# The even layer's output product: from two matmuls of 416 and 208 columns per step with two sums, to three matmuls of 208 columns with one sum

## The chip, the cores and the metric

The kernel runs on the eight cores of one Trainium2 chip, one program for all, each core with its own slice of the sequence as data. Cores 0 to 3 sit on one die and cores 4 to 7 on the other. The metric is the device time of the slowest core, in microseconds (us). TensorE (PE in the profile) multiplies, VectorE (DVE) and ScalarE (ACT) work elementwise, GpSimd (POOL) helps, and SyncE (SP) issues most of the transfers.

## What is computed

The reference is a trunk of two residual layers over 1024 frames and 16 meta tokens of width 1024, in float32. The even layer runs a stick-breaking attention and a diagonal state-space model side by side, concatenates their gated outputs and multiplies them by one matrix; the odd layer is a sliding-window attention:

```python
def _even_layer(h, ...):
    ...
    return jnp.concatenate([y_sb, y_ssm], axis=-1) @ w_out      # 1024 x 1024

for layer in range(DEPTH):          # DEPTH = 2
    if layer % 2 == 0:
        h = h + _even_layer(h, ...)
    else:
        h = h + _odd_layer(h, ...)
return h[:, N_META:]
```

The change touches the product with `w_out` and the `h +` in front of the even layer.

## The kernel before

Each core works on the 208 positions (`NQ`) that its own 128 outputs need: 64 of halo, 128 of its own, 16 meta tokens. Values lie transposed, features on the 128 partitions and positions along the free dimension. A weight matrix is cut into tiles of 128 output features; a tile has 8 blocks (`KD`) of 128 input features.

**Precision by splitting.** Weights and inputs are float32, but TensorE is fed a rounded kind (`fp32r`), so each operand is split into a rounded part and its rest: `round_tile` (L209, on ScalarE) writes `w_hi`, and `rest_tile` (L216) writes `w_lo` = raw - `w_hi`, on VectorE for most of the tiles here. A product takes three of the four combinations: hi x hi, hi x lo, lo x hi. `tile_product` (L230), used for the input projections of the even layer, issues them as three matmuls into the same columns. The first group of the q columns there has the same 208 columns as the product studied here.

**The odd stage.** The function `odd_stage` begins with the even layer's output product, since the layer after it consumes the result at once. Its work is:

- eight products `("eo", t)`, t = 0 to 7, one for each tile of `w_out`. Before the change, each of the 8 steps k of a product issues one matmul over both halves of the split mix, `mhi` and `mlo` (2 x 208 = 416 columns, L1681), with the rounded weights, and one of 208 columns with the rest of the weights (L1683), which adds onto the first half of the 416. So PSUM holds two partial results side by side.
- the residual sum on VectorE, step t of a loop over the eight products: `h1[t]` plus the first half (L1998), plus the second half (L1999), then the bank is given back, and `x1` = `h1` times the odd layer's norm weights (L2001).
- in the same loop, still on VectorE and in this order: the rest of the split of `x1[t-1]` (`x1_rest`, L1990), and the rest of a weight tile (`rest_to`, L216), three tiles ahead: step 1 makes that of `eo4`, step 4 that of `eo7`, step 5 that of `ok` and step 6 that of `ov`. Steps 0 and 1 differ from the others: `bias(0)` stands ahead of the loop and `bias(1)` behind step 1 (L1979, L1983).
- on ScalarE, once bank t is given back: the squares of `h1[t]` (L1824), the rounding of `x1[t]` (L1826) and of weight tiles (L209). GpSimd adds the squares (L1936).
- the first product of the odd layer, `("okv", 0)` (L1655 on TensorE, in the order of rows: 24 matmuls of 256 columns). It needs the tiles `ok` and `ov` whole. `("okv", 1)` follows, and behind it ScalarE may round the next pair of tiles.

**Order.** Every engine runs its instructions in the order in which they are written; semaphores tie them. The ring of PSUM banks has six places, so product t may run up to six ahead of the sum. Product t waits for its tile's rest (`wait_tile`), which from `eo4` on is made inside VectorE's loop. SyncE sends a tile's raw weights once VectorE has made the rest of the tile that was in that place (`send_tiles`, L195).

Of the kernel before, what the change touches and what calls it, by code (L numbers as in the profile page):

```python
# [21 lines left out]
ALU = mybir.AluOpType  # L22
# [9 lines left out]
KD = D // P  # L32
# [15 lines left out]
NQ = WIN + META  # L48
# [170 lines left out]
def wait_tile(m, pe, i):  # L219
    pe.wait_ge(*lo_done(m, i))  # L220
# [1270 lines left out]
def odd_stage(nc, m, a, area):  # L1491
# [12 lines left out]
    def cols(name, k, n, dt=F32):  # L1504
        return area.take(name, k * n, dt).rearrange("p (k n) -> p k n", k=k)
# [3 lines left out]
    both = split_mix[:, 0:2 * 8 * NQ].rearrange("p (j k n) -> p j k n", j=2, k=8)  # L1509
    mhi, mlo = both[:, 0], both[:, 1]  # L1510
    pt_hi, pt_lo = ([split_mix[:, 2 * BANK * (2 * j + i):2 * BANK * (2 * j + i + 1)].rearrange("p (b n) -> p b n", b=2)
                     for i in range(2)] for j in range(2))
    h1, x1 = cols("h1", 8, NQ), cols("x1", 8, NQ)
# [42 lines left out]
    ring = m.ring(m.banks[0:6], plan)  # L1556
# [45 lines left out]
    def lo_by(k):  # L1602

        return "dve"
# [17 lines left out]
    with nc.Block() as block:  # L1622
# [11 lines left out]
        def _(pe):  # L1634
            def sum_squares():

                pe.wait_ge(sq_added, KD - 1)
                nc.tensor.matmul(acc[:, 0:NQ], m.ones, sq1[:, 0, :], start=True, stop=True).then_inc(ms_done, 1)

            def turn_roots():  # L1640

                pe.wait_ge(rs_done, 1)
                for j, c in enumerate(BLOCKS + (OC,)):
                    last = nc.tensor.matmul(acc[0:c.stop - c.start, NQ + j:NQ + j + 1], rs1[:, c], m.ident[:, 0:1],
                                            start=True, stop=True, skip_group_check=True)
                last.then_inc(rs_moved, 1)

            def row_product(out, name, i, hi, lo, c, ks, first, before=None):

                t, whi, wlo = pair_of(name, i)  # L1650
                for k in ks:
                    if before:
                        before(k)
                    for j, (x, w) in enumerate(((hi, whi), (hi, wlo), (lo, whi))):
                        last = nc.tensor.matmul(out, x[:, k, c], w[:, :, k, :], start=(first and k == ks[0] and j == 0),  # L1655
                                                stop=(k == KD - 1 and j == 2), skip_group_check=True)
                return last

            def wait_pair(name, i):
                t = pair_of(name, i)[0]  # L1660
                wait_tile(m, pe, t)
                wait_tile(m, pe, t + 1)

            def pair_out(bank, r=P):
                return bank[0:r, 0:PW].rearrange("p (s n) -> p s n", s=2)

            def before_window(key):
                n = index[key]
                ring.wait_free(pe, n)
                b = ring.bank(n)  # L1670
                if key[0] == "eo":
                    t = key[1]
                    wait_tile(m, pe, TILE[f"eo{t}"])


                    whi, wlo = m.split[m.split_of[TILE[f"eo{t}"]]]
                    for k in range(KD):
                        if t == 0 and k % 2 == 0:
                            e = lo_by(k // 2)
                            pe.wait_ge(mix_lo_done[e], sum(1 for j in range(k // 2 + 1) if lo_by(j) == e))  # L1680
                        nc.tensor.matmul(b[:, 0:2 * NQ].rearrange("p (j n) -> p j n", j=2), whi[:, k], both[:, :, k, :],  # L1681
                                         start=(k == 0), stop=False, skip_group_check=True)
                        last = nc.tensor.matmul(b[:, 0:NQ], wlo[:, k], mhi[:, k, :], start=False, stop=(k == KD - 1),  # L1683
                                                skip_group_check=True)
                elif key[0] in ("okv", "oq"):
                    i = key[1]
                    wait_pair(key[0], i)

                    def x1_ready(k):
                        if key == ("okv", 0):  # L1690
                            e = lo_by(k)
                            pe.wait_ge(x1_lo_done[e], sum(1 for j in range(k + 1) if lo_by(j) == e))

                    c = BLOCKS[i] if key[0] == "okv" else OC
                    last = row_product(pair_out(b, c.stop - c.start), key[0], i, x1hi, x1lo, c, range(KD), True, x1_ready)
                elif key[0] == "kT":
                    ring.wait_emptied(pe, index["okv", 1])
                    for j, c in enumerate(BLOCKS):
                        r = c.stop - c.start
                        last = nc.tensor.transpose(b[:, c], krow[0:r, j, :], m.ident[0:r, 0:r])  # L1700
                else:
                    i = key[1]
                    ring.wait_emptied(pe, index["oq", 2 * i + 1])
                    for j in range(HG):
                        last = nc.tensor.transpose(b[:, P * j:P * j + P], rows[:, P * (HG * i + j):P * (HG * i + j) + P], m.ident)
                last.then_inc(ring.filled, 1)
                if key == ("okv", 0):
                    sum_squares()
                elif key == ("okv", 1):
                    turn_roots()  # L1710
# [26 lines left out]
            def weigh(n):  # L1737
                ts, r, h0 = heads(n)
                pe.wait_ge(pt_split, 2 * (n + 1))
                if n == 1:  # L1740
                    gates.wait_emptied(pe, gate_index["gT", 1])
                if n >= 2:
                    pe.wait_ge(gated, n - 1)
                for b, (_, used) in enumerate(pt):
                    for k, (v, p) in enumerate(((v_hi, pt_hi), (v_lo, pt_hi), (v_hi, pt_lo))):
                        last = nc.tensor.matmul(mixed[n % 2][0:HD, :], v[0:used, b, r], p[n % 2][0:used, b, :],  # L1746
                                                start=(b == 0 and k == 0), stop=(b == 1 and k == 2))
                last.then_inc(weighed, 1)
# [36 lines left out]
            for key in order:  # L1785
                if key == ("qT", 0):
                    gate(0)
                before_window(key)
# [155 lines left out]
        def _(dve):  # L1944
            c = Chain(dve, steps)
# [7 lines left out]
            def rest_to(i):  # L1953
                while rested[0] <= min(i, NT - 1):
                    if m.lo_by[rested[0]] == "dve":
                        rest_tile(m, dve, rested[0])
                    rested[0] += 1
# [13 lines left out]
            def bias(n):  # L1971

                ts, r, h0 = heads(n)

                def slope(j):
                    return 2.0 ** (-8.0 * (h0 + j + 1) / NH1)

                for j in range(HG):
                    ins = dve.tensor_scalar(bias_hi[:, h0 + j], dist, slope(j), None, ALU.mult)  # L1979
                ins.then_inc(bias_rounded, 1)  # L1980
                dve.wait_ge(bias_rounded, n + 1)
                for j in range(HG):
                    ins = dve.scalar_tensor_tensor(bias_lo[:, h0 + j], dist, slope(j), bias_hi[:, h0 + j].bitcast(F32),  # L1983
                                                   ALU.mult, ALU.subtract)
                ins.then_inc(bias_split, 1)

            def x1_rest(k):
                if lo_by(k) == "dve":
                    dve.wait_ge(x1_hi_done, k + 1)
                    dve.tensor_tensor(x1lo[:, k, :], x1[:, k, :], x1hi[:, k, :].bitcast(F32),  # L1990
                                      ALU.subtract).then_inc(x1_lo_done["dve"], 1)
# [3 lines left out]
            for t in range(8):  # L1995
                n = index["eo", t]
                ring.wait_filled(dve, n)
                c.link(dve.tensor_tensor(h1[:, t, :], h1[:, t, :], ring.bank(n)[:, 0:NQ], ALU.add))  # L1998
                dve.tensor_tensor(h1[:, t, :], h1[:, t, :], ring.bank(n)[:, NQ:2 * NQ], ALU.add).then_inc(ring.emptied["dve"], 1)  # L1999
                ring.wait_emptied(dve, n)  # L2000
                dve.tensor_scalar(x1[:, t, :], h1[:, t, :], m.p["od"][:, t:t + 1], None, ALU.mult).then_inc(x1_scaled, 1)  # L2001
                if t >= 1:
                    x1_rest(t - 1)
                rest_to(min(TILE["eo0"] + t + 3, TILE["ov"]))
                if t == 1:
                    bias(1)
# [191 lines left out]
```

## Time and profile before

| what | us |
| --- | --- |
| median of 3 runs | 486.49 |
| lowest and highest of the 3 | 484.63, 486.62 |
| the profiled execution's own time | 488.13 |
| its span on the slowest core (core 7) | 486.4 |
| the shortest span of the eight cores (core 1) | 477.3 |
| TensorE busy | 405.7 (83%) |
| VectorE busy | 341.9 (70%) |
| ScalarE busy | 209.9 (43%) |

The span runs from the first to the last instruction of a core; the profiled execution's own time is 1.7 us more than the span. Busy times are shares of the whole span, which has stages with different limits: the rows below are from the stretch from 364 to 407 us, where the changed lines run. The profile also tells the TensorE clock that was granted, as a share of 2.4 GHz: 1.00 is the upper level, 0.50 the lower level of 1.2 GHz, and 0.81 is seen on this core from the changed stretch on. A matmul's start in the records is sharp, its end is modelled, so costs are read from one start to the next.

### The profile page before, as it was taken

The page shows a single profiled execution, that of the slowest core. Times are in us where ns is not written, and L with a number is a line of the kernel's source. Part 1 is how long each engine was busy: PE and PEld are TensorE (multiplying, and loading weights), DVE is VectorE, ACT ScalarE, POOL GpSimd, SP SyncE. Part 2 cuts the span into 40 slices and gives each one's busy share as a digit, 9 for nine tenths or more (in the row PEclk, how much of TensorE's full clock was granted, in tenths as well). Part 3 has the DMA queues.
Part 4 walks back from the last instruction along what each step waited for, and adds up shares of the span by engine and source line. Part 5 has one row for each costly group of instructions (what it writes and reads, how often), then busy time and mean ns, then how long its engine had stood idle before and what let it go on. Part 6 is the DMA issues. An engine that isn't in the chain of part 4 may idle for free. (4 is left out here: it accounts for less than half of the span.)

```text
span 486.4 us, 7627 instructions; the slowest of 8 cores (477.3 to 486.4 us)
## 1 busy us (share of the span) xinstructions
PE 405.7 (83%) x3003; PEld 367.7 (76%) x3003; DVE 341.9 (70%) x697; ACT 209.9 (43%) x378; POOL 68.3 (14%) x73
## 2 busy tenths in 40 slices
PE   0898792876979998799699878999988779899777
PEld 0898792776979998799699645566777679889467
DVE  7764778895059999555556744799935998976790
ACT  5743401325640300444432414777533456647720
POOL 1000003300220030137532110111000220000000
PEclk9999897759889999799889997899998778888868
DMA  7984258833036020013200004010008555942021
GB/s 210 327 299 140 88 177 103 199 102 122 1 37 116 35 86 1 1 44 88 88 1 0 1 26 148 0 46 1 2 1 249 211 173 174 291 142 87 1 86 44
DMA packets 16852, 48.06 MB, mean 99 GB/s; under 512 B 5504, under 2 KB 6016, under 8 KB 16672
## 3 DMA queue, kind: packets, MB, share of 16 engines
q1 hardware_dynamic: 15472, 43.24, 28.6%
q0 software_dynamic: 768, 2.16, 3.4%
q10 hardware_dynamic: 576, 2.16, 1.3%
q8 instruction: 24, 0.39, 0.3%
q14 instruction: 12, 0.10, 0.1%
HBM read 43.69 MB, written 2.69 MB: 95 GB/s over the span
## 5 line engine op out<-in xcount | busy, mean ns | idle before, releaser
L230 PE MATMUL wide<-x_hi,w_hi_a 128*128 128x352 f32 (+1 forms) x224 | 75.3, 336 | 30.4 <-DVE w_lo_a L216 30.4
L230 PE MATMUL wide<-x_lo,w_hi_a 128*128 128x352 f32 (+1 forms) x224 | 74.4, 332 | 0.0
L230 PE MATMUL wide<-x_hi,w_lo_a 128*128 128x352 f32 (+1 forms) x224 | 74.1, 331 | 0.0
L230 PEld LDWEIGHTS wide<-x_hi,w_hi_a 128*128 128x128 f32 x224 | 47.7, 213 | 31.3 <-DVE w_lo_a L216 17.8
L1139 DVE RECIPROCAL squares<-squares 128x352 f32<-128x352 f32 (+1 forms) x16 | 34.0, 2127 | 29.6 <-ACT squares L1027 29.6
L209 ACT ACTIVATE w_hi_a<-w_raw_a 128x1024 fp32r<-128x1024 f32 x32 | 33.2, 1048 | 42.1 <-DMA w_raw_a<-w_even 18.6
L230 PEld LDWEIGHTS wide<-x_hi,w_lo_a 128*128 128x128 f32 x224 | 47.8, 214 | 0.0
L230 PEld LDWEIGHTS wide<-x_lo,w_hi_a 128*128 128x128 f32 x224 | 47.8, 213 | 0.0
L216 POOL TENSOR_TENSOR w_lo_a<-w_raw_a,w_hi_a 128x1024 fp32r<-128x1024 f32 x13 | 31.2, 2409 | 70.5 <-ACT w_hi_a L209 70.5
L952 PE MATMUL wide<-w_hi_a,x_hi 128*128 128x256 f32 (+1 forms) x104 | 31.2, 300 | 7.7 <-DVE k_or_s L1035 4.6
L216 DVE TENSOR_TENSOR w_lo_a<-w_raw_a,w_hi_a 128x1024 fp32r<-128x1024 f32 x19 | 23.6, 1243 | 13.9 <-ACT w_hi_a L209 13.8
L952 PE MATMUL wide<-w_lo_a,x_hi 128*128 128x256 f32 (+1 forms) x104 | 31.1, 299 | 0.0
L952 PE MATMUL wide<-w_hi_a,x_lo 128*128 128x256 f32 (+1 forms) x104 | 30.9, 297 | 0.0
L1016 ACT ACTIVATE squares<-k_or_s 128x352 f32<-128x352 f32 x12 | 6.0, 497 | 55.7 <-DVE k_or_s L1035 55.3
L1243 PE MATMUL wide<-k_or_s,q_diagonal 128*128 128x512 f32 (+2 forms) x48 | 26.8, 688 | 3.4 <-DVE q_diagonal L1427 3.4
L952 PEld LDWEIGHTS wide<-w_hi_a,x_hi 128*128 128x128 f32 (+1 forms) x104 | 20.8, 200 | 8.2 <-DVE k_or_s L1035 4.8
L1436 DVE TENSOR_TENSOR_SCAN stick<-stick,zero 128x896 f32<-128x896 f32 (+2 forms) x12 | 25.7, 2144 | 1.2 <-ACT stick L1359 1.2
L216 DVE TENSOR_TENSOR w_lo_b<-w_raw_b,w_hi_b 128x1024 fp32r<-128x1024 f32 x16 | 20.3, 1298 | 5.5 <-ACT w_hi_b L209 5.5
L932 POOL TENSOR_TENSOR squares_lo<-squares,squares_hi 128x352 fp32r<-128x352 f32 (+1 forms) x16 | 13.8, 863 | 65.0 <-ACT squares_hi L1018 61.1
L458 POOL DMA_DIRECT2D v_or_u<-u_reorder x16 | 9.0, 571 | 84.8 <-DMA u_reorder<-uT 71.0
L952 PEld LDWEIGHTS wide<-w_hi_a,x_lo 128*128 128x128 f32 (+1 forms) x104 | 20.9, 201 | 0.0
L1655 PE MATMUL wide<-w_hi_b,split_x 128*128 128x256 f32 (+1 forms) x80 | 18.3, 324 | 3.1 <-DVE w_lo_b L216 3.1
(366 smaller groups left out, 1097.8 us busy)
## 6 DMA issues: line engine op xcount, KB each, us to landing
w_raw_a<-w_even SPq DMA_DIRECT2D x24, 512.0 KB, 4.4
w_raw_b<-w_odd SPq DMA_DIRECT2D x12, 512.0 KB, 4.9
ca<-x_rows SPq DMA_DIRECT2D x8, 512.0 KB, 10.4
w_raw_a<-w_odd SPq DMA_DIRECT2D x6, 512.0 KB, 4.9
w_raw_b<-wo_odd SPq DMA_DIRECT2D x5, 512.0 KB, 4.0
x_ring<-x_cols SPq DMA_DIRECT2D x3, 704.0 KB, 9.5
k_or_s<-x_cols SPq DMA_DIRECT2D x3, 704.0 KB, 12.8
w_raw_a<-wo_even SPq DMA_DIRECT2D x4, 512.0 KB, 8.7
```

The costliest lines, as they stand in the source:

```text
L209: act.activation(m.split[m.split_of[i]][0], m.stage[m.stage_of[i]], ACT.Copy).then_inc(m.w_hi, 1)
L216: eng.tensor_tensor(lo, m.stage[m.stage_of[i]], hi.bitcast(F32), ALU.subtract).then_inc(lo_done(m, i)[0], 1)
L230: ins = nc.tensor.matmul(out, w[:, k], x[:, k, cols], start=(k == 0 and n == 0), stop=(k == KD - 1 and n == 2))
L458: pool.dma_start(m.uj[GC * j:GC * j + GC, 8 * t0:8 * t1, :], u_dram[t0:t1].rearrange("t (g c) j s -> j c (t g) s", c=GC)[j]).then_inc(u_mo ...
L932: pool.tensor_tensor(squares_lo[:, 0:w], squares[u % 2][:, 0:w], squares_hi[u % 2][:, 0:w].bitcast(F32), ALU.subtract).then_inc(sq_split, 1)
L952: last = nc.tensor.matmul(out, x[:, k, cols], w[:, 0:2, k, :], start=(k == 0 and j == 0), stop=(k == KD - 1 and j == 2))
L1016: act.activation(squares[u % 2][:, 0:w], dst, ACT.Square).then_inc(squared, 1)
L1139: dve.reciprocal(r, r).then_inc(inverted, 1)
L1243: nc.tensor.matmul(z[:, c], qd[:, i, :], m.kT[:, i // 3, c], start=True, stop=True, skip_group_check=True)
L1436: return dve.tensor_tensor_scan(back, back, zero.broadcast_to((P, n)), first, ALU.mult, ALU.add)
L1655: last = nc.tensor.matmul(out, x[:, k, c], w[:, :, k, :], start=(first and k == ks[0] and j == 0), stop=(k == KD - 1 and j == 2), skip_gro ...
```

## The change

Each step of the product becomes three matmuls of 208 columns (hi x hi, hi x lo, lo x hi) into one region of 208 columns; the rounded weights are loaded twice in a step. PSUM then holds the complete product, and VectorE adds it to the residual in one instruction. The other engines' programs are as they were.

```diff
@@ before_window, TensorE @@
-                        nc.tensor.matmul(b[:, 0:2 * NQ].rearrange("p (j n) -> p j n", j=2), whi[:, k], both[:, :, k, :],
-                                         start=(k == 0), stop=False, skip_group_check=True)
-                        last = nc.tensor.matmul(b[:, 0:NQ], wlo[:, k], mhi[:, k, :], start=False, stop=(k == KD - 1),
-                                                skip_group_check=True)
+                        for j, (w, x) in enumerate(((whi, mhi), (whi, mlo), (wlo, mhi))):
+                            last = nc.tensor.matmul(b[:, 0:NQ], w[:, k], x[:, k, :], start=(k == 0 and j == 0),
+                                                    stop=(k == KD - 1 and j == 2))
@@ the loop over t, VectorE @@
-                c.link(dve.tensor_tensor(h1[:, t, :], h1[:, t, :], ring.bank(n)[:, 0:NQ], ALU.add))
-                dve.tensor_tensor(h1[:, t, :], h1[:, t, :], ring.bank(n)[:, NQ:2 * NQ], ALU.add).then_inc(ring.emptied["dve"], 1)
+                dve.tensor_tensor(h1[:, t, :], h1[:, t, :], ring.bank(n)[:, 0:NQ], ALU.add).then_inc(ring.emptied["dve"], 1)
```

## Rows read from the trace of the kernel before

**Rows 1.** The head of the page.
```profile
span 486.4 us, 7627 instructions; the slowest of 8 cores (477.3 to 486.4 us)
```

**Rows 2.** The chain that ended last, 355 to 486 us: start us, us, what.
```profile
364.35 8.27 DMA w_raw_b<-wo_even
...
395.82 1.57 DVE w_lo_b L216
...
397.64 4.74 PE wide L1655 x24
...
402.81 3.17 PE wide L1655 x24
```

**Rows 3.** Timeline of VectorE: start us, us, engine line op, out<-in, shapes.
```profile
379.23 1.22 DVE L216 TENSOR_TENSOR w_lo_b<-w_raw_b,w_hi_b 128x1024 fp32r<-128x1024 f32 x1
...
391.51 0.36 DVE L1998 TENSOR_TENSOR h<-h,wide 128x208 f32<-128x208 f32 x1
391.90 0.37 DVE L1999 TENSOR_TENSOR h<-h,wide 128x208 f32<-128x208 f32 x1
392.31 0.33 DVE L2001 TENSOR_SCALAR x<-h,params_sb 128x208 f32<-128x208 f32 x1
392.55 0.37 DVE L1990 TENSOR_TENSOR split_x<-x,split_x 128x208 fp32r<-128x208 f32 x1
392.83 1.66 DVE L216 TENSOR_TENSOR w_lo_b<-w_raw_a,w_hi_b 128x1024 fp32r<-128x1024 f32 x1
394.42 0.35 DVE L1998 TENSOR_TENSOR h<-h,wide 128x208 f32<-128x208 f32 x1
```

**Rows 4.** Timeline of TensorE where it waited; in brackets the idle time and its releaser.
```profile
375.01 0.50 PE L1681 MATMUL wide<-split_mix,w_hi_b 128*128 128x416 f32 x1 [1.79 <-DVE w_lo_b L216]
...
380.50 0.67 PE L1681 MATMUL wide<-split_mix,w_hi_b 128*128 128x416 f32 x1 [2.46 <-DVE w_lo_b L216]
...
397.64 0.54 PE L1655 MATMUL wide<-w_hi_b,split_x 128*128 128x256 f32 x1 [2.90 <-DVE w_lo_b L216]
```

**Rows 5.** Timeline of TensorE, the first matmul of adjacent steps k, three places.
```profile
366.29 0.36 PE L1681 MATMUL wide<-split_mix,w_hi_a 128*128 128x416 f32 x1
...
366.58 0.36 PE L1681 MATMUL wide<-split_mix,w_hi_a 128*128 128x416 f32 x1
...
381.71 0.59 PE L1681 MATMUL wide<-split_mix,w_hi_b 128*128 128x416 f32 x1
...
382.27 0.59 PE L1681 MATMUL wide<-split_mix,w_hi_b 128*128 128x416 f32 x1
...
392.14 0.41 PE L1681 MATMUL wide<-split_mix,w_hi_a 128*128 128x416 f32 x1
...
392.49 0.41 PE L1681 MATMUL wide<-split_mix,w_hi_a 128*128 128x416 f32 x1
```

**Rows 6.** Timeline of TensorE in the q projection, 208 columns: ends of two unbroken stretches.
```profile
234.10 0.42 PE L230 MATMUL wide<-x_hi,w_hi_a 128*128 128x208 f32 x1
...
236.88 0.41 PE L230 MATMUL wide<-x_lo,w_hi_a 128*128 128x208 f32 x1
...
239.19 0.27 PE L230 MATMUL wide<-x_hi,w_hi_a 128*128 128x208 f32 x1
...
241.76 0.27 PE L230 MATMUL wide<-x_hi,w_lo_a 128*128 128x208 f32 x1
```

**Rows 7.** Stretches: from:to, us, PE busy (matmuls), granted clock, DMA share, GB/s.
```profile
234.10:237.00 2.90, 2.90 (x15) 0.50 0.03 6
239.10:241.80 2.70, 2.70 (x26) 1.00 0.00 0
365.30:367.70 2.40, 2.38 (x16) 1.00 0.56 186
380.60:383.90 3.30, 3.30 (x12) 0.50 0.60 221
391.70:394.70 3.00, 3.00 (x18) 0.81 0.53 178
```

## The prediction

> **What bounds the kernel now.** I read the page's head first: the slowest core's span is 486.4 us, of cores between 477.3 and 486.4 [rows 1]. The sums are made against this span; the execution that it belongs to took 488.13 us, and the median of the runs is 486.49 us, so I subtract the gain from the median.
>
> Next I read the chain that ended last, in the stretch of the changed lines. A transfer of the raw weights opens it [rows 2]; then it stays on VectorE until the rest of tile `ov` is made, at 395.82 for 1.57 us; then TensorE runs the two row products of the odd layer from 397.64 on. So from some 375 to 397 us the bound is VectorE's loop, and TensorE is a passenger. The reader should see in TensorE's own timeline that it stands idle before three products, each time until VectorE has made a tile's rest: 1.79, 2.46 and 2.90 us [rows 4]. The last of these, before 397.64, is the one on the chain.
>
> VectorE's timeline gives the loop's anatomy [rows 3]: sum 391.51, second sum 391.90, scaling 392.31, rest of x1 392.55, rest of a weight tile 392.83, next sum 394.42. A step is 2.91 us without a gap.
>
> **What the change removes.** The second sum goes, and with it the link between the two. What VectorE gets back is start to start: 391.90 - 391.51 = 0.39 us a step [rows 3]; the sum that stays costs what the second one costs now. The rest of `ov` is made in step 6, behind seven sums (steps 0 to 6): 7 x 0.39 = 2.7 to 2.8 us. It is then finished at 395.82 + 1.57 - 2.8 = 394.6 instead of 397.4. The eighth removal, in step 7, lies beside the row product that has begun by then; I cost it at nothing. The product's last step k needs x1's last rest, and that moves up too; if it did not, the row product's own 4.74 us would cover it [rows 2].
>
> The start of the loop doesn't come earlier: the rest of `eo3` waits for ScalarE's rounding, that for the transfer issued at 364.35 which takes 8.27 us [rows 2], and `bias(0)` follows. So nothing is gained ahead of step 0.
>
> **What the change adds: 64 weight loads and 64 matmuls.** The columns are the same, 624 a step k. Counted by columns alone TensorE would pay nothing. The q projection has just this form, three 208-column matmuls per step into one region, so its price can be read [rows 6, 7]: at granted clock 1.00, 24 matmuls begin between 239.19 and 241.76, which is 2.57 / 23 = 0.112 us each; at 0.50, the level of 1.2 GHz, 13 intervals between 234.10 and 236.88 make 0.214 us. At the lower level that is what 256 columns at 1.2 GHz take, not 208: each such matmul appears to wait for its weight load.
>
> The step of before is [rows 5, 7]: 366.58 - 366.29 = 0.29 to 0.30 us at 1.00, 382.27 - 381.71 = 0.56 at 0.50, 392.49 - 392.14 = 0.35 at 0.81. Three 208s are 0.335 at 1.00 and 0.64 at 0.50. At 0.81 the trace of before has none. Bounds: from below, three at the 1.00 price, 0.335; from above, the half-level price scaled by the clock, 0.214 x 0.50 / 0.81 = 0.132, so 0.396, and the 256-column matmuls of the second row product come to the same 3.17 / 24 = 0.132 [rows 2]. I take the upper bound, as the load seems to set the pace. A product of 8 steps then goes from 2.8 to 3.2 us at 0.81, from 2.4 to 2.7 at 1.00 and from 4.5 to 5.1 at 0.50: TensorE becomes some 14% slower here. That it gets faster is excluded at 1.00 and 0.50 by the rows; at 0.81 the lower bound would make it 2.7 us instead of 2.8, a gain that nothing waits for.
>
> The Trainium skill ("TensorE: Matmul & The Clock Gate", section "LDWEIGHTS (loading the stationary operand)") puts a load at its columns divided by 1.2, in ns, whatever the matmul behind it has. For 128 columns that is 107 ns, an estimate by that page, and 24 of them make 2.56 us a product where my rows make 2.7. The page speaks against this change as my rows do: the columns stay and a load is added.
>
> **Is that hidden?** I follow core 7. Products 0 to 2 start at 365.3; at 1.00 they take 3 x 2.7 and end at 373.4, at 0.81 3 x 3.2 and end at 374.9. Product 3 can't begin before 375.01, as the tile comes then [rows 4], so they are covered by that idle time; without it they would cost up to 1.2 us. Product 3 runs to 378.2. The rest of `eo4` is made behind two shortened sums: 379.23 + 1.22 - 0.8 = 379.65 [rows 3]. Product 4 runs from there; most of it was at the 0.50 level before [rows 7], so I give it up to 5.1 us: 384.8. The rests of `eo5`, `eo6` and `eo7` follow one VectorE step of 2.91 - 0.39 = 2.5 us apart, from 384.6 on, so TensorE (3.2 us a product) is now the slower of the two, and the products end at 388.0, 391.2 and 394.4. The rest of `ov` is there at 394.6. VectorE still comes last, by 0.2 us. On a core at 1.00 the margin is larger. So 2.8 us are gained at the start of the row product, and 2.3 where TensorE comes last by a little.
>
> **What comes with it.** The first row product took 4.74 us, the second 3.17, both of 24 matmuls of 256 columns [rows 2]: the first ran mostly at the lower level, behind 2.90 us of idle time. With TensorE idle only 0.2 us there, it may keep 0.81 and give back up to 4.74 - 3.17 = 1.6 us. But levels also fall elsewhere, and the slowest core is the one that had the worst of them. I take 0.6 of it: 2.8 + 0.6 = 3.4 us. Everything behind (ScalarE rounds the next pair when the second row product ends, SyncE sends a tile when a rest is made) hangs on these same events, so it shifts whole. Time: 486.5 - 3.4 = 483.1.
>
> **The rivals.**
> - *Forecast, 0.66.* VectorE's loop gets shorter and ends last. Gain 2.3 to 4.4 us, in rare runs more: 482.1 to 484.2, point 483.1. For it: the unbroken steps [rows 3] and the 2.90 us of idle TensorE [rows 4].
> - *TensorE becomes the bound of the loop, 0.14.* With products 4 and 5 both at the lower level: 379.65 + 5.1 + 5.1 + 3.2 + 3.2 = 396.3, only 1.3 us ahead of 397.64: 485.2. For it: the margin of 0.2 us. Against: the level fell behind idle time of 2.46 us [rows 4], and there is less of it now.
> - *The gain is lost behind, 0.13.* The row products start earlier but the next tiles or ScalarE's roundings don't, gain 0 to 1.5 us: 485.7. Against: no transfer stands in the chain behind 373 us.
> - *Slower, by the clock, 0.05.* The eight products back to back tie with today's 397.64 at (397.64 - 365.3) / 8 = 4.04 us each. At the lower level one is 5.1: if the level stood through all eight, 365.3 + 41 = 406.3, 8.7 us late, 495.2. It takes about five of eight at that level to be slower by over 0.5%. Today it is about one.
> - *Slower, by loads that don't overlap, 0.02.* If nothing of a load lay under a running matmul, a matmul would cost the load's 0.112 us and its columns' time (a third of the 0.29 us step, 0.10): 0.21 x 24 = 5.0 us, above the same 4.04: 365.3 + 40.3 = 405.6, 494.5. Against: 0.112 us is all that one takes [rows 6]. The Trainium skill (same page, "Part 3: Packing small matmuls — row/col tiling", "The mechanism") says that a load overlaps a matmul in flight only where the row groups differ; here they don't, and by that rule, the trace disagrees.
>
> **How the numbers follow.** Some 0.5% (2.4 us) is what a measurement of this kernel can tell from no change, so the bound is 484.1. Of the forecast's 0.66, 0.62 lies beyond it, 0.04 within. Faster 0.62; within 0.04 + 0.14 + 0.13 = 0.31; slower 0.07. The range reaches from a gain of 5.7 (2.8, the 1.6, and one more lower-level stretch gone) to no gain at all: 480.8 to 486.6. The forecast's own is 482.1 to 484.2.
>
> **What the profile after would show.** One sum per step, 0.37 us, and steps of 2.5 us between sums from step 2 on. TensorE: 192 matmuls of 208 columns in the eight products, 0.112 us apart at 1.00, 0.132 at 0.81, 0.214 at 0.50. The idle time before the first row product falls from 2.90 to under 1 us on core 7, and that product starts 2.3 to 2.8 us earlier relative to the loop's first sum. If the sums are 2.9 us apart still, the step on VectorE is wrong; if the row product waits for nothing but the products before it, TensorE was dearer than I take it; if it starts earlier and the end does not, the loss is behind.

## The result, and the profile after

| | us |
| --- | --- |
| changed kernel, median of 6 runs (lowest, highest) | 482.31 (481.17, 483.11) |
| kernel before, median of 6 runs | 485.32 |
| ratio, with its 95% interval | 0.9932 (0.9911 to 0.9954) |
| repeated on another chip, ratio with its interval | 0.9935 (0.9911 to 0.9959) |

The change makes the kernel 0.7% faster, 3.0 to 3.3 us; 483.1 had been forecast. Some executions of any version run some per cent longer, with a lower clock on one die; the ratios are those of the others alone.

The page of the kernel after starts with its span, the one row to set beside [rows 1]; the next two rows are the busy times.

```profile
span 480.2 us, 7747 instructions; the slowest of 8 cores (473.6 to 480.2 us)
## 1 busy us (share of the span) xinstructions
PE 399.8 (83%) x3067; PEld 363.5 (76%) x3067; DVE 339.2 (71%) x689; ACT 210.0 (44%) x378; POOL 67.8 (14%) x73
```

The 64 new matmuls and 64 new weight loads are there, the eight sums are gone (697 to 689 instructions on VectorE). The span fell by 6.2 us, twice what the runs give: the slowest core is core 3 now, and the mild clock of core 7 (0.81 [rows 7]) is in no core of this profile. One execution's slowest core is not the change's effect. So I compare the same core first. The timeline of VectorE on core 7 after, which answers to [rows 3]:

```profile
389.09 0.36 DVE L1997 TENSOR_TENSOR h<-h,wide 128x208 f32<-128x208 f32 x1
389.48 0.33 DVE L1999 TENSOR_SCALAR x<-h,params_sb 128x208 f32<-128x208 f32 x1
389.73 0.37 DVE L1989 TENSOR_TENSOR split_x<-x,split_x 128x208 fp32r<-128x208 f32 x1
390.01 1.66 DVE L216 TENSOR_TENSOR w_lo_b<-w_raw_a,w_hi_b 128x1024 fp32r<-128x1024 f32 x1
391.60 0.36 DVE L1997 TENSOR_TENSOR h<-h,wide 128x208 f32<-128x208 f32 x1
```

A step is 391.60 - 389.09 = 2.51 us; it was 2.91. Next TensorE on the same core, where the first row product starts (answers to the last of [rows 4]), with VectorE's first sum:

```profile
376.46 0.36 DVE L1997 TENSOR_TENSOR h<-h,wide 128x208 f32<-128x208 f32 x1
...
394.43 0.36 PE L1655 MATMUL wide<-w_hi_b,split_x 128*128 128x256 f32 x1 [1.92 <-DVE w_lo_b L216]
```

A measure that shows the change on every core is the time from the first sum to the first row product, called **the loop** from here on. On core 7 it is 394.43 - 376.46 = 17.97 us. Before it was 397.64 - 376.85 = 20.79, from this row of VectorE and the last of [rows 4]:

```profile
376.85 0.36 DVE L1998 TENSOR_TENSOR h<-h,wide 128x208 f32<-128x208 f32 x1
```

Over the cores:

| mean of the 8 cores, us | before | after | difference |
| --- | --- | --- | --- |
| start to the first sum | 375.35 | 375.59 | +0.24 |
| the loop | 20.80 | 18.15 | -2.65 |
| from the first row product to the end | 84.5 | 82.9 | -1.6 |
| span | 480.6 | 476.6 | -4.0 |

Seven cores have 17.95 to 17.99 us in the loop, and core 3, the slowest, has 19.37. (Its span of 480.2 us is hardly above the 480.0 of core 4, whose loop took 17.96: both began the loop some 3 us later than the mean, at 378.86 and 378.24.) There the chain of what ended last leaves VectorE:

```profile
384.97 1.58 DVE w_lo_b L216
386.60 11.40 PE wide L1682 x72
398.03 0.38 DVE h L1997
```

Three whole products (72 matmuls) are the chain, from 386.60 to 398.03. VectorE's timeline on this core shows the sums of steps 5 and 6 waiting for products, and the stretches of core 3 show why (from:to, us, busy time and instructions of PE, PEld, DVE, ACT and POOL, granted clock, DMA share, GB/s):

```profile
392.09 0.37 DVE L1997 TENSOR_TENSOR h<-h,wide 128x208 f32<-128x208 f32 x1 [0.54 <-PE wide L1682]
...
395.35 0.37 DVE L1997 TENSOR_TENSOR h<-h,wide 128x208 f32<-128x208 f32 x1 [0.68 <-PE wide L1682]
```

```profile
386.70:393.50 6.80, 6.80 (x34) 6.80 (x35) 6.16 (x12) 4.12 (x8) 1.85 (x3) 0.53 0.53 197
393.50:398.00 4.50, 4.49 (x41) 4.31 (x39) 3.72 (x5) 0.74 (x2) 0.73 (x2) 1.00 0.46 170
```

From 386.7 to 393.5 the grant was 0.53, nearly all at the lower level, 34 matmuls in 6.8 us; from 393.5 on it was 1.00, 41 in 4.5 us. The loop of this core is 1.4 us longer than that of the others. I put that down to the dearer products at the lower level: three of them made the chain here, and at the price of before (0.56 a step k against 0.64, 0.29 against 0.335) they would have taken some 1.4 us less, an estimate from [rows 5] and [rows 6].

### The profile page after: what moved, and what is told of

Read it like the earlier page. It is cut to its first block and busy times, and to the rows that moved or that the text cites. A ratio compares the mean times of both kernels' runs of the same rounds, so it can differ in the third digit from the quotient of the medians.

```text
span 480.2 us, 7747 instructions; the slowest of 8 cores (473.6 to 480.2 us)
## 1 busy us (share of the span) xinstructions
PE 399.8 (83%) x3067; PEld 363.5 (76%) x3067; DVE 339.2 (71%) x689; ACT 210.0 (44%) x378; POOL 67.8 (14%) x73
## 3 DMA queue, kind: packets, MB, share of 16 engines
q0 software_dynamic: 768, 2.16, 3.7%
q10 hardware_dynamic: 576, 2.16, 1.5%
## 5 line engine op out<-in xcount | busy, mean ns | idle before, releaser
L952 PE MATMUL wide<-w_hi_a,x_hi 128*128 128x256 f32 (+1 forms) x104 | 30.5, 293 | 9.4 <-DVE k_or_s L1035 6.3
L1444 DVE TENSOR_TENSOR weights<-weights,stick 128x896 f32<-128x896 f32 (+2 forms) x12 | 20.0, 1665 | 0.4
```

Source lines behind the costliest of these rows:

```text
L952: last = nc.tensor.matmul(out, x[:, k, cols], w[:, 0:2, k, :], start=(k == 0 and j == 0), stop=(k == KD - 1 and j == 2))
L1444: dve.tensor_tensor(w, w, left[:, 1:n + 1], ALU.mult).then_inc(weighted, 1)
```

## The experiments

Eleven runs follow: e9 is the changed kernel once more, and e11 is e5 once more. The loop, in us, is read from the profile of each; the ratios are to the kernel before on the same chip. e1, e2, e5 and e6 ran on one chip, e9 to e12 on another.

| run | loop | ratio (95% interval) |
| --- | --- | --- |
| before | 20.8 on all cores | 1 |
| changed | 18.0, one core 19.4 | 0.9932 (0.9911 to 0.9954) |
| e9: changed, again | 18.0, one core 19.4 | 0.9935 (0.9911 to 0.9959) |
| e1: second sum alone left out | 18.0 on all (17.95 to 18.06) | 0.9922 (0.9888 to 0.9956) |
| e2: three matmuls, two sums | 20.8 on all | 0.9933 (0.9897 to 0.9969) |
| e10: three matmuls, two sums, nothing left out | 20.8 on all | 0.9998 (0.9975 to 1.002) |
| e3: half the columns | 27.9 to 30.5 | run once, 490.6 us (before 488.7) |
| e4: half the weights | 17.9 on all | run once, 485.9 us (before 488.7) |
| e6: before, no scaling | 16.6 to 17.0 | 0.9921 (0.9888 to 0.9954) |
| e5: changed, no scaling | 15.1 to 17.4 | 0.9841 (0.9774 to 0.9907) |
| e11: e5 again | 15.1 to 15.7, one core 17.1 | 0.9867 (0.9817 to 0.9917) |
| e12: mixed, no scaling | 15.5 on all | 0.9863 (0.9817 to 0.9909) |
| e13: no sums on GpSimd | 15.3, one core 17.1 | run once, 482.0 us (before 483.7) |

For e9 a ratio of 0.993 and a loop of 18.0 us, up to 1.5 more on cores with stretches at the lower level, had been expected; a mean over the cores above 18.3 would have told of loads that cost time. The mean is 18.15.

### VectorE's half alone (e1)

```diff
-                c.link(dve.tensor_tensor(h1[:, t, :], h1[:, t, :], ring.bank(n)[:, 0:NQ], ALU.add))
-                dve.tensor_tensor(h1[:, t, :], h1[:, t, :], ring.bank(n)[:, NQ:2 * NQ], ALU.add).then_inc(ring.emptied["dve"], 1)
+                dve.tensor_tensor(h1[:, t, :], h1[:, t, :], ring.bank(n)[:, 0:NQ], ALU.add).then_inc(ring.emptied["dve"], 1)
```

> VectorE's half of the change alone: the matmuls are those of before (416 and 208 columns), and the second sum is left out, so the product's part hi x lo does not reach the residual. My theory: the gain is VectorE's, seven sums of 0.39 to 0.40 us ahead of the rest of tile ov, so the time from the first sum to the first row product falls from 20.8 to 18.0 us on every core, and the whole kernel gains 2.8 to 3.3 us, ratio 0.993 to 0.994; as TensorE stays cheaper here (2.4 us a product at the upper level), the core that waited for products in the changed kernel (19.4 us) should come to 18.0 as well. Rival, TensorE's new price eats a real part of the gain in the changed kernel: this one would then be over 1 us faster than the changed kernel, ratio 0.991 or less. Rival, the gain is of the clock and not of the sum: ratio near 1.000 or as scattered as the clock.

VectorE's first sum and the first row product on core 3, where TensorE came closest to being late:

```profile
372.19 0.36 DVE L1998 TENSOR_TENSOR h<-h,wide 128x208 f32<-128x208 f32 x1
...
390.15 0.39 PE L1655 MATMUL wide<-w_hi_b,split_x 128*128 128x256 f32 x1 [0.33 <-DVE w_lo_b L216]
```

The loop is 18.0 us on all eight cores, as the theory had it, so one sum less per step is the whole gain in the loop. No core here had quite the case of core 3 of the changed kernel: the longest stretch at the lower level is some 7 us (core 5, with 18.06 us in the loop), where that core had some 10. The ratio, 0.9922, can't be told from the 0.9932 of the full change, but on this chip it shows little: e2 below has 0.9933 beside the same runs of the kernel before, with nothing gained in the loop. The rival (over 1 us better than the changed kernel) is neither shown nor excluded by time; by the loop, TensorE's half costs nothing on seven cores of eight, and on one up to the 1.4 us estimated above.

### TensorE's half alone (e2 and e10)

```diff
-                        nc.tensor.matmul(b[:, 0:2 * NQ].rearrange("p (j n) -> p j n", j=2), whi[:, k], both[:, :, k, :],
-                                         start=(k == 0), stop=False, skip_group_check=True)
-                        last = nc.tensor.matmul(b[:, 0:NQ], wlo[:, k], mhi[:, k, :], start=False, stop=(k == KD - 1),
-                                                skip_group_check=True)
+                        for j, (w, x, o) in enumerate(((whi, mhi, 0), (whi, mlo, NQ), (wlo, mhi, 0))):
+                            last = nc.tensor.matmul(b[:, o:o + NQ], w[:, k], x[:, k, :], start=(k == 0 and j == 0),
+                                                    stop=(k == KD - 1 and j > 0), skip_group_check=True)
```

(This is e10. e2 had `start=(k == 0 and j < 2)`, a second start flag; as the expectation of e10 says, it leaves hi x hi of the first step k out of the product.)

> TensorE's half alone: three matmuls of 208 columns per step, but into the two regions of before, and both sums stay. My theory: TensorE gets dearer, a product 2.7 us instead of 2.4 at the upper level and 5.1 instead of 4.5 at the lower, and all of it lies in idle time, as VectorE's step of 2.91 us decides: 20.8 us from the first sum to the first row product, ratio 0.999 to 1.001. Rival, TensorE's price reaches the end: 8 products of 0.27 us make 2.1 us, ratio up to 1.004, and steps between sums above 2.91 us.

> TensorE's half alone once more, three matmuls of 208 columns in the two regions of before, with one start flag for the whole bank (the run before this one of the same kind had a second start flag that dropped hi x hi of the first step k from the product). Theory: 20.8 us from the first sum to the first row product on every core, and the whole kernel equal to before, ratio 0.998 to 1.002: TensorE's price lies in idle time. The ratio of 0.993 that the unmended run had would then be chance of the clock, and does not come back. If it does come back, three matmuls save something outside this loop that I do not know, and the second sum is not what the change gained by.

Both have 20.8 us in the loop on every core. e2's ratio of 0.9933 missed what I expected, at the same loop. e10's 0.9998 is what I expected: to within its interval of 0.2% (1 us) the three matmuls by themselves bring and cost nothing in this kernel. e9, the changed kernel, ran on the same chip beside the same runs of the kernel before and has 0.9935; what it has less than e10 is the second sum. That pair, and not e1's ratio, shows in time what the sum is worth. What made e2 faster than its loop explains stays open: it ran on another chip, beside another set of runs of the kernel before, and it leaves a part of the product out. The same doubt of some 0.7% lies on the other ratios of that chip (e1, e5, e6). TensorE's and VectorE's rows of e10, core 6: first sum, two steps k, second sum, first row product.

```profile
380.09 0.36 DVE L1997 TENSOR_TENSOR h<-h,wide 128x208 f32<-128x208 f32 x1
...
397.06 0.38 PE L1682 MATMUL wide<-split_mix,w_hi_a 128*128 128x208 f32 x2
397.28 0.27 PE L1682 MATMUL wide<-split_mix,w_lo_a 128*128 128x208 f32 x1
397.39 0.39 PE L1682 MATMUL wide<-split_mix,w_hi_a 128*128 128x208 f32 x2
...
400.89 0.36 PE L1655 MATMUL wide<-w_hi_b,split_x 128*128 128x256 f32 x1 [3.01 <-DVE w_lo_b L216]
```

A step k is 397.39 - 397.06 = 0.33 us, as predicted from the q projection (0.335), and the first row product still waits 3.01 us for VectorE.

### What a load costs (e3, e4)

e3, 104 columns in each matmul; e4, 64 columns of weights in each load:

```diff
-                            last = nc.tensor.matmul(b[:, 0:NQ], w[:, k], x[:, k, :], start=(k == 0 and j == 0),
+                            last = nc.tensor.matmul(b[:, 0:NQ // 2], w[:, k], x[:, k, 0:NQ // 2], start=(k == 0 and j == 0),
```

```diff
-                            last = nc.tensor.matmul(b[:, 0:NQ], w[:, k], x[:, k, :], start=(k == 0 and j == 0),
+                            last = nc.tensor.matmul(b[0:HD, 0:NQ], w[:, k, 0:HD], x[:, k, :], start=(k == 0 and j == 0),
```

> The price of a matmul and its weight load, measured apart: the changed kernel with 104 columns in each matmul of the eight products instead of 208; the sum is over these 104 too, and the product's other half of the positions is left out. If the weight load sets the pace, a matmul starts 0.107 to 0.112 us after the last at the upper level, as with 208 columns, and 0.213 at the lower. If the columns set it, the distance falls to about half, 0.05 to 0.06 us (0.09 at the lower level).

> The other side of the same question: 208 columns, but only 64 of the 128 columns of the weights are loaded (the product's upper 64 output features are left out, and the sum is over 64 partitions). If the load of 128 columns set the pace, the distance now falls to that of the 208 columns alone, 0.087 to 0.095 us at the upper level and 0.173 to 0.18 at the lower. If the load was no limit, it stays at 0.112 and 0.213.

Timeline and one stretch of TensorE in e3, core 6 (the stretch's columns are those of [rows 7]):

```profile
396.80 0.41 PE L1682 MATMUL wide<-split_mix,w_lo_b 128*128 128x104 f32 x1
397.02 0.63 PE L1682 MATMUL wide<-split_mix,w_hi_b 128*128 128x104 f32 x2
397.44 0.41 PE L1682 MATMUL wide<-split_mix,w_lo_b 128*128 128x104 f32 x1
```

```profile
396.00:401.00 5.00, 5.00 (x25) 0.50 0.30 105
```

Three matmuls of 104 columns take 397.44 - 396.80 = 0.64 us at the lower level, exactly what three of 208 take [rows 6]. Half the columns save nothing: at this level the load sets the pace. The upper level could not be compared, as e3 hardly had it in these products. e4 is the counterpart, first on core 1 at 1.00, then on core 3 at 0.81:

```profile
384.90 0.35 PE L1682 MATMUL wide<-split_mix,w_hi_a 128*64 128x208 f32 x2
...
385.47 0.36 PE L1682 MATMUL wide<-split_mix,w_hi_a 128*64 128x208 f32 x2
```

```profile
384.00:386.00 2.00, 1.99 (x21) 1.00 0.49 150
```

```profile
387.24 0.38 PE L1682 MATMUL wide<-split_mix,w_hi_b 128*64 128x208 f32 x2
387.45 0.28 PE L1682 MATMUL wide<-split_mix,w_lo_b 128*64 128x208 f32 x1
387.56 0.38 PE L1682 MATMUL wide<-split_mix,w_hi_b 128*64 128x208 f32 x2
```

```profile
385.50:388.00 2.50, 2.41 (x23) 0.81 0.55 169
```

With half the load two steps k take 385.47 - 384.90 = 0.57 us at 1.00, so one takes 0.285 and a matmul 0.095, at the upper end of what was expected (0.087 to 0.095); with whole loads a step was 0.33 (e10). At 0.81 a step k is 387.56 - 387.24 = 0.32 us, against 0.40 with whole loads (e5 below). The columns are the same in both, so at 1.00 and at 0.81 too it was the load that set the pace.

### No scaling on VectorE (e6, e5, e11)

ScalarE rounds `h1` times the norm weights at once, VectorE takes the rest from `h1`, and L2001 goes:

```diff
-                act.wait_ge(x1_scaled, t + 1)
-                act.activation(x1hi[:, t, :], x1[:, t, :], ACT.Copy).then_inc(x1_hi_done, 1)
+                act.activation(x1hi[:, t, :], h1[:, t, :], ACT.Identity, scale=m.p["od"][:, t:t + 1]).then_inc(x1_hi_done, 1)
...
-                    dve.tensor_tensor(x1lo[:, k, :], x1[:, k, :], x1hi[:, k, :].bitcast(F32),
-                                      ALU.subtract).then_inc(x1_lo_done["dve"], 1)
+                    dve.scalar_tensor_tensor(x1lo[:, k, :], h1[:, k, :], m.p["od"][:, k:k + 1], x1hi[:, k, :].bitcast(F32),
+                                             ALU.mult, ALU.subtract).then_inc(x1_lo_done["dve"], 1)
```

> The same removal of VectorE's scaling in the kernel before (two sums, matmuls of 416 and 208 columns). Theory: VectorE's step falls from 2.91 to 2.66 us, TensorE's product of 2.4 us stays below it at the upper level: 19.1 us from the first sum to the first row product, gain 1.7 us, ratio 0.9965. If VectorE's loop were not the bound, nothing would be gained. Beside the run of the changed kernel without scaling it tells whether TensorE's added loads or VectorE's second sum are the dearer at a shorter loop: the difference of both is 2.8 us if TensorE's loads still lie in idle time, and less than 2 us if they do not.

> A version that might beat both: the changed kernel, and VectorE's separate scaling (0.24 us a step, start to start) goes too: ScalarE rounds h1 times the norm weights in one instruction and VectorE makes the rest from h1 directly. Theory (VectorE decides as long as its step is longer than a product): its step falls from 2.50 to 2.26 us, seven steps make 1.7 us more, so 16.3 us from the first sum to the first row product, and ratio 0.990. Rival, TensorE has become the bound by its added loads: a product takes 2.7 us at the upper level, so the sums from step 5 on wait for products, the loop stops near 17 us, and the gain over the changed kernel is 0.5 to 1 us, ratio 0.991 to 0.992, less on cores at the lower level.

> The changed kernel without VectorE's scaling once more, beside the mixed version. 15.1 us from the first sum to the first row product at granted clock 1.00 and 16.7 at 0.81, where TensorE's products of 2.68 and 3.20 us decide; ratio to before 0.984 to 0.990.

Both loops came out shorter than expected: 16.65 us on six cores of e6 where 19.1 was expected, and 15.1 to 15.3 us on four cores of e5 where 16.3 was. In time e6 was better than the expected 0.9965, while the intervals of e5 and e11 reach the expected 0.990. VectorE and GpSimd in e6, core 6:

```profile
391.49 0.36 DVE L1997 TENSOR_TENSOR h<-h,wide 128x208 f32<-128x208 f32 x1
...
392.17 0.43 DVE L1989 SCALAR_TENSOR_TENSOR split_x<-h,params_sb,split_x 128x208 fp32r<-128x208 f32 x1
392.52 1.22 DVE L216 TENSOR_TENSOR w_lo_b<-w_raw_b,w_hi_b 128x1024 fp32r<-128x1024 f32 x1
393.65 0.36 DVE L1997 TENSOR_TENSOR h<-h,wide 128x208 f32<-128x208 f32 x1
```

```profile
392.74 1.48 POOL L1935 TENSOR_TENSOR mix<-mix 128x208 f32<-128x208 f32 x1 [0.69 <-ACT mix L1824]
```

The step is 2.16 us instead of 2.91: 0.3 from the scaling, and 0.44 because the rest of a weight tile takes 1.22 us and no longer 1.66. GpSimd's addition, in turn, takes 1.48 us. The next section takes this up.

In e5 the loop is short enough for TensorE to decide, which was the rival of its expectation. On core 4, VectorE's timeline, with TensorE's stretch of 3.0 us beneath:

```profile
391.63 0.37 DVE L1996 TENSOR_TENSOR h<-h,wide 128x208 f32<-128x208 f32 x1 [1.19 <-PE wide L1682]
...
394.83 0.37 DVE L1996 TENSOR_TENSOR h<-h,wide 128x208 f32<-128x208 f32 x1 [1.34 <-PE wide L1682]
```

```profile
388.00:391.00 3.00, 3.00 (x24) 0.81 0.83 208
```

The sums are one product apart, 3.20 us at 0.81, and 2.68 on the cores at 1.00: both are the prices of the prediction (3.2 and 2.7), and the upper bound of 0.396 us for a step k at 0.81 was the right choice. The loop is then 15.1 to 15.3 us on four cores at the upper level (1.00, one at 0.89 in the mean), 16.65 on three at 0.81, and 17.4 on one at 0.69 in the mean. So the added loads no longer lie in idle time: e5's loop is 1.3 to 1.5 us shorter than e6's at 1.00, not 2.8, and at 0.81, where cores of both stood, it is the same 16.65.

### GpSimd's part (e13)

```diff
-                    pool.tensor_tensor(sq1[:, 0, :], sq1[:, 0, :], sq1[:, k, :], ALU.add).then_inc(sq_added, 1)
```

> The changed kernel with GpSimd's seven additions of squares left out (the norm of the odd layer is then taken from one of the eight blocks of squares only). It asks why taking away a scaling of 0.33 us shortened VectorE's step by 0.74. Theory: VectorE's rest of a weight tile takes 1.65 us when GpSimd's addition of 0.65 us has started just before it, and 1.22 us when nothing of GpSimd's runs or when GpSimd comes second. Then the rest takes 1.22 us in every step here, the step falls from 2.50 to 2.07 us and the time from the first sum to the first row product from 18.0 to about 15.9 us, less what products come late. Rival, the 1.65 us have another cause (a transfer, ScalarE): they stay at 1.65, and the step at 2.50.

Core 2 of e13, VectorE:

```profile
382.92 0.33 DVE L1993 TENSOR_SCALAR x<-h,params_sb 128x208 f32<-128x208 f32 x1
383.16 0.37 DVE L1983 TENSOR_TENSOR split_x<-x,split_x 128x208 fp32r<-128x208 f32 x1
383.44 1.22 DVE L216 TENSOR_TENSOR w_lo_b<-w_raw_b,w_hi_b 128x1024 fp32r<-128x1024 f32 x1
384.58 0.36 DVE L1991 TENSOR_TENSOR h<-h,wide 128x208 f32<-128x208 f32 x1
```

The theory holds: the rest of a weight tile takes 1.22 us in every step where five of six took 1.66, and the step 2.07 instead of 2.50. The loop came to 15.3 us, 0.6 less than expected. In part that is `bias_hi` (L1978 after, L1972 here), behind the second weight tile: four instructions that took 1.23 us together and take 0.80 now, so GpSimd's additions had held these up as well.

### The mixed version (e12)

On top of e6, products 0 to 3 have the changed form and products 4 to 7 that of before:

```diff
+                        if t < 4:
+                            for j, (w, x) in enumerate(((whi, mhi), (whi, mlo), (wlo, mhi))):
+                                last = nc.tensor.matmul(b[:, 0:NQ], w[:, k], x[:, k, :], start=(k == 0 and j == 0),
+                                                        stop=(k == KD - 1 and j == 2))
+                            continue
...
+                if t >= 4:
+                    c.link(dve.tensor_tensor(h1[:, t, :], h1[:, t, :], ring.bank(n)[:, NQ:2 * NQ], ALU.add))
```

> A version that might beat all: no scaling on VectorE, products 0 to 3 as three matmuls with one sum (TensorE waits for a transfer there anyway), products 4 to 7 as 416 and 208 columns with two sums. Theory: VectorE's loop keeps four of the eight removed sums, and TensorE's last four products take 2.4 us at 1.00 and 2.8 at 0.81 in place of 2.7 and 3.2. So the time from the first sum to the first row product is 15.1 us at either clock: as good as all one-sum at 1.00, and 1.5 us better at 0.81. Ratio to before 0.983 to 0.988, and 0.997 to 1.000 against the one with all three-matmul products. Rival, the products are not what those cores wait for: then two-sum steps cost 0.39 us each, three of them, and it is 1.2 us slower than the other.

The loop is 15.5 us on all eight cores, where e5's ran to 17.4. That is not the same clock, though: in the loop five cores of e12 had 1.00 and the lowest had 0.85 in the mean (core 3), while in e5 three stood at 0.81 throughout. That the loop keeps its 15.5 at 0.81 is not shown. I had expected 15.1; TensorE still waited 1.07 us for VectorE at the first row product on core 7, so the two-sum steps of 2.17 us decide, and my sum was 0.4 us short. That is the rival's mechanism at a third of its price. In time e12 and e11 can't be told apart (0.9863 and 0.9867 of before, 479.6 and 480.5 us). Both medians lie 2 to 3 us below the changed kernel's 482.5 us on that chip; the interval of e11 still touches that of e9.

## Why the prediction was right

- *What bounds it.* Right. Taking away VectorE's second sum alone shortens the loop by what the full change does (e1), and TensorE's half alone moves nothing, neither in the loop nor in time (e10, beside e9).
- *Seven sums of 0.39 us, 2.7 to 2.8 us.* Right: 20.8 to 18.0, 2.8 us on seven cores.
- *The price of the added loads.* Right at each clock: 0.33 us a step k at 1.00 (e10), 0.64 at the lower level (core 3 after, from 387.37 to 388.01; the same with 104 columns in e3), 3.20 us a product at 0.81 (e5). The Trainium skill ("TensorE: Matmul & The Clock Gate", "LDWEIGHTS (loading the stationary operand)") puts the load at 107 ns for 128 columns. At 1.00 the trace agrees, with 0.112 us from matmul to matmul. At 0.50 it does not: there it is 0.213 us, whether 104 or 208 columns follow.
- *TensorE stays hidden by a small margin.* Right on most cores, and for another reason than in the text. I worked it out with the 0.81 clock of core 7, margin 0.2 us. In the profile after no core was at 0.81 in the loop; core 7 ran at 1.00 but for a stretch at the lower level from 380 to 383 us, and had 1.92 us to spare, where the prediction's signs had said under 1 us. The margin was small elsewhere: 0.3 us on cores 2, 4 and 6, whose stretch at the lower level came later in the loop. That the sum's margin of 0.2 us comes so near is luck, as it was worked out for another clock. The rival with two products at the lower level, to which I gave 0.14, came true on one core of eight in each of two profiles of the changed kernel, each time with 1.4 us lost. A rival stated for the whole kernel happened in part; of the two, only core 3 was also the slowest core, and by 0.2 us.
- *The clock gives back 0.6 us.* This is the mis-sized term. The first row product, from its first matmul to the sum of squares behind it, took 4.4 to 4.6 us on four cores before and 2.9 to 3.3 on the other four; after, it took 2.9 on all eight. That is 0.8 us in the mean (3.74 to 2.91), 1.5 where it occurs. But the medians fell by 3.0 us, not 3.4, and on the second chip by 3.7 (by the ratio, 3.2): the mechanism is in the rows, while its worth for the slowest core is not settled. The link to idle time is seen in e10: on the four cores with 3.01 us idle ahead of that product it took 4.4 us, and of the four with 1.9 us three took 2.9 and one 4.4. Idle time is not the whole of it: in e1 it was 2.49 us on two cores, and the product took 2.9 on one and 4.2 on the other.
- *Everything behind shifts whole.* Supported: from the first row product to the end it is 82.9 us in both profiles of the changed kernel, and 84.5 before. Most of the difference is no gain of the change: cores 6 and 7 were at 0.81 before, with 87.6 and 88.8 us. The other six took 79.6 us before from the end of the first row product on, and the eight took 80.0 after, so nothing else was won or lost there beyond 0.4 us.

## What to carry to other kernels

Find the engine whose instructions stand one behind another in the chain, count what the edit takes from that engine alone, and price what it adds on the others at each clock that the trace shows. Here a matmul of 208 columns cost its weight load of 128 columns at each clock seen: merging two matmuls that share weights saves a load, and splitting them is free only while TensorE waits anyway. Once a bound is shortened, look at once for the next one: here one more removal made TensorE decide, and the version that uses each form where its engine has time had the same loop on all cores, though no better time than the other and under a higher clock. And compare the same stretch on all cores: the slowest core is chosen in part by when its loop begins, which the change does not touch.

## What the runs showed that I had not expected

**VectorE and GpSimd hold each other up, and the order decides who waits.** Where GpSimd's addition starts first, VectorE's rest takes 1.66 us (after, core 7, where it starts at 390.01, 0.05 behind GpSimd):

```profile
389.96 0.64 POOL L1935 TENSOR_TENSOR mix<-mix 128x208 f32<-128x208 f32 x1 [1.88 <-ACT mix L1823]
```

Where VectorE is first (e6, by 0.22), VectorE takes 1.22 and GpSimd 1.48. Without GpSimd's additions (e13), 1.22. By the Trainium skill ("SBUF — State Buffer", "Who interferes with whom") an instruction of VectorE with two inputs in SBUF, as this one is, contends with one of GpSimd that reads SBUF, and the order of issue decides who blocks. The trace agrees: the second one loses, 0.44 us on VectorE or 0.84 us on GpSimd. Removing a 0.3 us instruction was worth 0.75 us for that reason, as it put VectorE first.

**With 104 columns the clock stayed at the lower level.** In e3 the granted clock was 0.50 from 376 to 400 us on every core, though TensorE was busy for all of the 19 us from 376 to 395, and on every core the sums of the last steps were 5.12 us apart. The loop took up to 30.5 us instead of 18.0. Why the grant did not rise is not shown. Leaving out half the columns of these products made the kernel no faster than the one before: 490.6 us against 488.7, each run once on the same chip.
